# Row halves in turn in a linear-attention mixer, products of ones in three norm waits, and one wait per sum before the first down products

## The chip, the cores and the metric

The kernel runs on one core of one Trainium2 chip. The metric is the device time of one execution in microseconds (us), lower is better. Everything is float32.

## The reference, cut to what matters

Two blocks follow each other on a sequence of 256 tokens with 2048 channels. The first has two layers. Each layer normalises `x`, multiplies it by a wide `w_in`, runs three mixers beside each other (gated linear attention, gated delta rule, differential attention), and multiplies their joined outputs by `w_out`:

```
for l in range(DEPTH):                       # DEPTH = 2
    h = rms_norm(x, norm_w[l]) * (1 + scale) + shift
    (gq, gk, gv, ...) = split(h @ w_in[l])
    o_gla = gla_chunked(...); o_gdn = gated_delta_chunked(...); o_diff = diff_attention(...)
    x = x + gate * (concat([o_gla, o_gdn, o_diff]) @ w_out[l])
```

The first mixer has 4 heads, keys of 64 and values of 128 channels, in chunks of 64 tokens:

```
att = where(causal, einsum('bhncd,bhnsd->bhncs', q_e, k_e), 0.0)
o_intra = einsum('bhncs,bhnsv->bhncv', att, v)
o = o_intra + einsum('bhncd,bhndv->bhncv', q_e, s_prev)     # s_prev: state before each chunk
```

The second block has one layer: norm, `w_in_2`, an RWKV mixer with a convolution and a Fourier mixer, `w_out_2`, then a norm and a feed-forward part, and a last norm:

```
x = x + ga1 * yx
x = x + ga2 * ((silu(h @ w_gate) * (h @ w_up)) @ w_down),   h = modulate(rms_norm(x))
```

## The kernel before, in words

**Dense products.** Activations lie in on-chip memory with channels on the partitions. Weights stream from memory as tiles of 2048 x 256 (2 MB) into a ring of two, later three, slots. In the first block one tile is 32 dense products: a 128x128 weight piece times 128x256 activations. The profile records each float32 product as two matmul records and two weight loads. `dense_to(count)` (L358 on) issues dense products until `count` of the layer's are issued, and waits at each tile's start for its load and for its PSUM bank.

**The order of the first block.** The order on TensorE is written out by hand: the table `steps_between(l)` (L68) says how many dense products of `w_in` go between two steps of the mixers. `step(name)` issues them and then the mixer's small products follow. Before the step `out` there are 20 dense products in layer 0 and 32 in layer 1, and after it, before `rows`, 20 in layer 0 and 32 in layer 1. The counts are absolute: a product issued earlier is not issued again.

**The first mixer on TensorE.** Two heads share a tile of 128 partitions: head `par` = 0 has its 64 key channels on partitions 0 to 63, `par` = 1 on 64 to 127. The scores (L460) are 8 products of 64 rows, 128 weight columns and 128 moving columns, first all of `par` 0, then all of `par` 1. The step `out` (L481 to L497) makes for each `par`, each pair of heads `c` and each half of the tokens `tt` one product of the values with the scores (L489, 128 rows) and then one or two products with a state (L494, 64 rows, 64 moving columns) into the same PSUM region, in all 8 and 12 products. The last one signals `gla_out`, on which ScalarE copies the result.

**The norms.** At the end of the first block's layer 0 (L674 to L682), of layer 1 (L1692 in the second block's program) and after `w_out_2` (L1788 to L1792), TensorE multiplies the squares of `x` by a matrix of ones into a PSUM bank. VectorE, ScalarE and VectorE again turn the sum to a reciprocal root. Then 16 chunks are scaled on VectorE and shifted on ScalarE (`h_ready`, `h_ready_2`), and TensorE's first products wait for them chunk by chunk (L371, L1697, L1777).

**The feed-forward part.** Products of the second block are made with seven instead of eight quarter products (`seven`, L1748). GpSimd makes the sums of the weight quarters (L1582 to L1587, signal `ff_sum`), VectorE the sums of the right side (`right_sums`, L2434 to L2443), and VectorE adds up what comes out. `w_down` has rows for 44 chunks, which are taken in three groups `g` of 16, 16 and 12 chunks. The sums for group 0 are made early; those for groups 1 and 2 follow when the last gate and up products are out of PSUM (L2515 to L2517). Before the first product of each group TensorE waits for `down_t`, which is signalled by the last of the group's four sums. A group of 16 is 7 regions of 16 records each.

Of the kernel before, what the change touches and what calls it, by code (L numbers as in the profile page):

```python
# [14 lines left out]
P = 128  # L15
# [143 lines left out]
PER_TURN = {'load0': 304, 'load1': 304, 'load2': 0, 'tiles_done': 38, 'evac0': 19, 'evac1': 19, 'pair_end': 1, 'vec_done': 48, 'ang_red': 0, 'rope_abs': 0, 'half0_loaded': 256, 'half1_loaded': 256, 'half2_loaded': 128, 'half3_loaded': 128, 'open0_loaded': 0, 'open1_loaded': 0, 'open2_loaded': 0, 'sq_sum': 0, 'late0_loaded': 0, 'late1_loaded': 0, 'in0_loaded': 0, 'in1_loaded': 0, 'aside_used': 0, 'gate_loaded': 16, 'at_rope': 1, 'p_ypre': 1, 'dl_out': 1, 'p_y': 2, 'y_scaled': 3, 'out_stored': 80, 'y_scaled_pool': 2, 'c_loaded': 16, 'cols_loaded': 16, 'const_loaded': 16, 'pos_loaded': 16, 'wsm_loaded': 16, 'wlr_loaded': 16, 'narrow': 1, 'crow_loaded': 0, 'mix_ready': 4, 'ctx_loaded': 16, 'vec_loaded': 32, 'c2_loaded': 16, 'at_rec': 2, 'ff_sum': 372, 'h_scaled': 16, 'h_scaled_2': 32, 'cells_loaded': 16, 'pair_loaded': 32, 'gla_z': 1, 'p_z': 2, 'dl_P0': 6, 'p_P': 10, 'gla_ln': 1, 'p_mask': 8, 'dl_inv': 12, 'p_BRr': 2, 'gla_kt': 1, 'p_tm': 2, 'dl_kb': 1, 'p_streams': 1, 'gla_cum': 1, 'p_akr': 4, 'dl_ug': 1, 'p_bonus': 1, 'gla_exps': 8, 'p_exp': 2, 'dl_z': 1, 'p_strr': 1, 'at_root': 2, 'ff_t': 2, 'c3_loaded': 16, 'rs_copied': 1, 'x_sq': 8, 'x_ssq': 1, 'h_ready': 16, 'lam_prod': 1, 'lam_sum': 1, 'nar_copied': 1, 'nar_T': 1, 'gla_ktT': 1, 'gla_scores': 1, 'dl_glog': 1, 'dl_gcum': 1, 'gla_ktok': 1, 'gla_ds': 1, 'gla_att': 1, 'gla_state': 1, 'gla_out': 1, 'dl_rows': 1, 'dl_sq': 4, 'gla_norm_in': 1, 'dl_ssq': 1, 'dl_rec': 1, 'dl_brow': 2, 'dl_nb': 1, 'dl_kk': 1, 'dl_vs': 2, 'dl_vT': 1, 'dl_aT': 1, 'dl_vtok': 1, 'dl_A': 1, 'dl_kT': 1, 'dl_af': 2, 'dl_x0': 1, 'dl_mT0': 5, 'dl_mT1': 5, 'dl_P1': 6, 'dl_Pc0': 6, 'dl_Y0': 6, 'dl_Pc1': 6, 'dl_Y1': 6, 'dl_v0': 1, 'dl_v0c': 1, 'dl_s1': 1, 'dl_s1c': 1, 'dl_ks': 1, 'dl_r1': 1, 'dl_v1': 1, 'dl_v1c': 1, 'o_sq': 2, 'o_ssq': 2, 'o_rec': 2, 'o_nb': 2, 'at_sq': 2, 'at_ssq': 2, 'o_normed': 1, 'at_nb': 2, 'at_normed': 2, 'at_scores': 8, 'at_max': 8, 'at_a': 4, 'at_aT': 4, 'at_aTc': 4, 'at_out': 4, 'csq_2': 2, 'ssq_2': 4, 'sq_2': 24, 'h_ready_2': 32, 'in_t': 2, 'ft_1': 2, 'at_ms': 2, 'ft_copied': 2, 'ft_2': 1, 'lora_act': 2, 'p_ksq': 1, 'p_kssq': 1, 'mix_ft': 2, 'lam_exp': 1, 'mix_gate': 4, 'dl_ms': 1, 'p_kms': 1, 'dl_dec': 1, 'p_sig': 4, 'gla_zb': 1, 'p_kbig': 1, 'p_kbc': 1, 'p_tokT': 8, 'p_tokc': 8, 'p_AX': 2, 'p_BR': 2, 'gb_copied': 1, 'p_aTc': 2, 'p_xt': 1, 'p_xs': 2, 'p_Pc': 10, 'p_x0': 2, 'p_Y': 10, 'at_exp': 16, 'p_xm': 8, 'p_sub': 10, 'p_bv': 2, 'p_bvc': 2, 'p_u': 2, 'p_uc': 4, 'p_g': 2, 'p_rhs': 2, 'p_kk': 1, 'p_reff': 2, 'p_Zread': 2, 'p_rt': 2, 'p_step': 2, 'p_gs': 12, 'p_state': 12, 'p_yread': 2, 'p_mean': 1, 'dl_outc': 1, 'p_ysq': 1, 'p_var': 1, 'p_bg_read': 1, 'p_vms': 1, 'down_t': 3, 'down_read': 8, 'rs_diag': 1, 'rs_spread': 2, 'c_done': 0, 'act_step': 29, 'x_ms': 1, 'x_root': 1, 'dl_ebeta': 1, 'dl_ln': 1, 'gla_blast': 1, 'dl_gcr': 2, 'dl_eg': 2, 'dl_diff': 1, 'dl_root': 1, 'o_ms': 2, 'o_root': 2, 'c_next': 0, 'act_start': 28, 'c_last': 1, 'ms_2': 4, 'root_2': 4, 'c_scaled': 1, 'ff_first': 77, 'in_conv': 11, 'p_act': 12, 'p_kroot': 1, 'p_krec': 1, 'p_cs': 2, 'p_aT': 2, 'p_yc': 1, 'p_vroot': 1, 'x_new': 16, 'c_again': 1, 'ff_prod': 22, 'ff_silu': 21, 'y_ready': 8, 'dve_start': 427, 'dve_step': 205, 'mod_done': 1, 'p_dve': 17, 'p_ak': 1, 'p_kd': 1, 'p_norm': 1}  # L159
# [55 lines left out]
def first_block(nc, ctx, A, B):  # L215
# [128 lines left out]
    def pe_layer(pe, l):  # L344
# [4 lines left out]
        def done(ins, name):  # L349
            S(name).inc(ins)  # L350
# [105 lines left out]
        for par in range(2):  # L456
            for c in range(2):
                for tt in range(TT):
                    n = 2 * c + tt
                    mm = pe.matmul(PS[:, 4 + par, n * P:(n + 1) * P],  # L460
                                   g_ke[64 * par:64 * par + 64, c, tt * P:(tt + 1) * P],
                                   g_qe[64 * par:64 * par + 64, c, tt * P:(tt + 1) * P], start=True, stop=True)
# [21 lines left out]
        for par in range(2):  # L484
            for c in range(2):
                for tt in range(TT):
                    out = PS[:, 6 + par, c * T + tt * P:c * T + (tt + 1) * P]
                    v = Pj[:, 48 + 2 * c + tt, par * P:(par + 1) * P]
                    mm = pe.matmul(out, v, g_att[:, 4 * par + 2 * c + tt, :], start=True, stop=False, skip_group_check=True)  # L489
                    for half in range(2):  # L490
                        n = 2 * tt + half
                        if n == 0:
                            continue
                        mm = pe.matmul(out[:, 64 * half:64 * half + 64], g_state[64 * par:64 * par + 64, n - 1, c, :],  # L494
                                       g_qe[64 * par:64 * par + 64, c, 64 * n:64 * n + 64], start=False, stop=(half == 1),
                                       skip_group_check=True)
        done(mm, "gla_out")  # L497
# [182 lines left out]
        if l < NL - 1:  # L680
            S("x_ssq").inc(square_sums_next(pe, l, NOUT - 1))

# [632 lines left out]
def second_block(nc, ctx, A, B, out):  # L1315
# [360 lines left out]
    def pe_program(pe):  # L1676
# [3 lines left out]
        def ready(q):  # L1680
            pe.wait_ge(load[SLOT[q]].sem, loaded(q))
            pe.wait_ge(read_sig(q).sem, read(q))
# [9 lines left out]
        done(squares_before(pe, NOUT - 1), "ssq_2")  # L1692
        ready(Q_IN[0])
# [54 lines left out]
        def seven(q, x, t, bank2, first=True, last=True, order=(0, 1, 6, 3, 4, 2, 5)):  # L1748

            n, nk = place[q], chunks_of(q)  # L1750
            side, h = S_[n % 2], nk // 2
            plan = {0: (quarter(q, 0, nk), right(x, 0, 0), 0), 1: (quarter(q, 1, nk), right(x, 1, 0), 0), 6: (quarter(q, 3, nk), t[:, 3], 0),
                    3: (side[:, 0], t[:, 0], 1), 4: (quarter(q, 2, nk), t[:, 2], 2), 2: (side[:, 1], t[:, 1], 3), 5: (side[:, 2], right(x, 1, 1), 4)}
            opened = set()
            for r in order:
                w, m, after = plan[r]
                if after:
                    need(S("ff_sum"), 4 * n + after)
                for k in range(h):
                    mm = pe.matmul(regions(bank2, r), w[:, k * P:(k + 1) * P], m[:, k, :], start=(first and k == 0 and r // 4 not in opened),  # L1760
                                   stop=(last and k == h - 1), skip_group_check=True)
                    opened.add(r // 4)
            mm.then_inc(tiles_done.sem, 1)
# [27 lines left out]
        square_sums(NOUT - 2)  # L1791
        done(square_sums(NOUT - 1), "ssq_2")  # L1792

# [14 lines left out]
        for j in range(NOUT):  # L1808
            if j < 2:
                pe.wait_ge(read_sig(Q_DN[j]).sem, read(Q_DN[j]))  # L1810
            else:
                need(S("down_read"), j - 1)
            for g in range(3):
                q = Q_DN[3 * j + g]
                pe.wait_ge(load[SLOT[q]].sem, loaded(q))
                if j == 0:
                    need(S("down_t"), g + 1)
                seven(q, hid(g), T_dn[g], j % 2, g == 0, g == 2)
# [502 lines left out]
    def dve_program(v):  # L2321
# [112 lines left out]
        def right_sums(x, t, done=None, ks=slice(None)):  # L2434
# [3 lines left out]
            do(v.tensor_tensor(t1, b, a, ALU.subtract))  # L2438
            settle()
            do(v.tensor_tensor(t2, d, t1, ALU.subtract))  # L2440
            do(v.tensor_tensor(t3, d, b, ALU.subtract))
            settle()
            do(v.tensor_tensor(t4, c, t2, ALU.subtract), done)  # L2443
# [55 lines left out]
        for n, q in enumerate(Q_FF):  # L2499
# [10 lines left out]
            if n == 19:  # L2510
# [3 lines left out]
                right_sums(hid(0), T_dn[0], S("down_t"))  # L2514
        settle()  # L2515
        right_sums(hid(1), T_dn[1], S("down_t"))
        right_sums(hid(2), T_dn[2], S("down_t"))  # L2517
# [233 lines left out]
def build(nc, A, out):  # L2751
    with ExitStack() as ctx:
# [4 lines left out]
        def S(name):  # L2757
            if name not in sigs:
# [25 lines left out]
                 load=[S(f"load{i}") for i in range(RING)], spare=spare[:, :], tiles_done=S("tiles_done"), evac=[S("evac0"), S("evac1")])  # L2784
        evac, tiles_done = B["evac"], B["tiles_done"]
# [153 lines left out]
```

## Time and profile before

| | |
|---|---|
| median of 3 runs | 3144.25 us (3142.85 to 3145.92) |
| profiled execution, its own time | 3135.84 us |
| its span in the trace | 3134.0 us |
| TensorE matmul busy | 2995.1 us (96%) |
| TensorE weight load busy | 2702.2 us (86%) |
| VectorE busy | 1604.7 us (51%) |
| GpSimd busy | 1184.2 us (38%) |
| ScalarE busy | 565.1 us (18%) |
| mean granted TensorE clock | 0.986 |
| memory traffic | 583.04 MB, mean 186 GB/s |

The span is the time from the first to the last recorded instruction; the execution's own time lies around it. PE is TensorE's matmul side, PEld its weight loads, DVE is VectorE, ACT ScalarE, POOL GpSimd. A busy PE says only that a matmul is in flight. The granted clock (PEclk) is a share of full speed: 1.00 is 2.4 GHz and 0.50 is 1.2 GHz.

### The profile page before, as it was taken

How to read it: one execution, taken by the hardware profiler on the slowest of the kernel's cores; microseconds unless marked ns; L12 is line 12 of the kernel's file. 1: busy time of each engine (PE TensorE's matmuls, PEld its weight loads, DVE VectorE, ACT ScalarE, POOL GpSimd, SP SyncE). 2: the span in 40 equal slices, each digit the busy share in tenths (PEclk: the TensorE clock that was granted, in tenths of full speed). 3: DMA queues.
4: the chain of work that ended last, by engine and by line, in shares of the span. 5: the costliest groups of instructions: out<-in, count | busy, mean ns of one | idle time of the engine just before them, and what ended most of it. 6: DMA issues, size and time to landing. Idle time of an engine off the chain costs nothing.

```text
span 3134.0 us, 68803 instructions
## 1 busy us (share of the span) xinstructions
PE 2995.1 (96%) x31828; PEld 2702.2 (86%) x31828; DVE 1604.7 (51%) x2262; ACT 565.1 (18%) x1041; POOL 1184.2 (38%) x657
## 2 busy tenths in 40 slices
PE   6999999999999999999998888988999999999998
PEld 5888888878888888687797777777989999999998
DVE  5755564556576313688933677765754131113232
ACT  1122112030210211200003555552110000000000
POOL 0000000100000000253572544443679777777775
PEclk9999999999999999999999999999999999999999
DMA  9954766865355535477741000002656444444442
GB/s 386 424 219 154 275 282 242 343 248 205 145 202 215 201 132 228 182 274 294 270 180 53 7 9 7 9 4 115 251 205 245 169 162 168 180 164 148 175 169 101
DMA packets 54159, 583.04 MB, mean 186 GB/s; under 512 B 6224, under 2 KB 6256, under 8 KB 8048
## 3 DMA queue, kind: packets, MB, share of 16 engines
q1 hardware_dynamic: 37856, 466.11, 39.2%
q0 software_dynamic: 16016, 112.54, 9.2%
q8 instruction: 250, 4.10, 0.5%
q14 instruction: 37, 0.30, 0.0%
HBM read 576.52 MB, written 2.10 MB: 185 GB/s over the span
## 4 chain that ended last, share of the span: by engine, by line
PE 82%; DVE 9%; DMA 4%; issue 3%; ACT 1%; POOL 1%; POOLq 0%; SPq 0%; DVEq 0%
PE PS L1760 28%; PE PS L371 20%; PE PS L671 7%; PE PS L1714 5%; PE PS L368 3%; PE PS L416 2%; DMA ring<-in_w_vec_dram 2%; DVE ring L2350 2%; PE PS L1943 1%; PE PS L1962 1%; DMA ring<-in_w_start_dram 1%; PE PS L1886 1%; PE PS L1697 1%; PE PS L1777 1%; PE PS L1960 1%
## 5 line engine op out<-in xcount | busy, mean ns | idle before, releaser
L371 PE MATMUL PS<-H,ring 128*128 128x256 f32 x2944 | 662.1, 383 | 3.9 <-ACT H L713 3.9
L371 PEld LDWEIGHTS PS<-H,ring 128*128 128x128 f32 x2944 | 557.1, 192 | 88.7 <-issue 13.4
L1760 PE MATMUL PS<-H,ring 128*128 128x128 f32 x3424 | 402.8, 275 | 0.0
L1760 PEld LDWEIGHTS PS<-H,ring 128*128 128x128 f32 x3424 | 392.5, 192 | 0.1
L329 POOL DMA_DIRECT2D ring<-in_w_vec_dram x64 | 33.8, 528 | 869.3 <-DVE ring L927 660.5
L2454 DVE TENSOR_TENSOR W<-W,PS 128x256 f32<-128x256 f32 x58 | 24.4, 421 | 620.9 <-ACT W L2097 620.8
L1760 PE MATMUL PS<-H,W 128*128 128x128 f32 x2624 | 313.4, 275 | 0.0
L1760 PEld LDWEIGHTS PS<-H,W 128*128 128x128 f32 x2624 | 303.1, 192 | 0.0
L1582 POOL TENSOR_TENSOR W<-ring 128x1024 f32<-128x1024 f32 (+1 forms) x74 | 175.0, 2365 | 231.8 <-PE PS L1760 163.6
L671 PE MATMUL PS<-H,ring 128*128 128x256 f32 x1024 | 221.7, 379 | 2.9 <-DVE H L1225 2.9
L671 PEld LDWEIGHTS PS<-H,ring 128*128 128x128 f32 x1024 | 194.4, 190 | 30.0 <-issue 3.7
L1584 POOL TENSOR_TENSOR ring<-ring 128x1024 f32<-128x1024 f32 (+1 forms) x74 | 186.8, 2524 | 5.8
L1585 POOL TENSOR_TENSOR W<-W,ring 128x1024 f32<-128x1024 f32 (+1 forms) x74 | 182.7, 2468 | 0.0
L1587 POOL TENSOR_TENSOR W<-ring,W 128x1024 f32<-128x1024 f32 (+1 forms) x74 | 172.6, 2332 | 5.8
L2190 ACT ACTIVATE ring<-PS 128x512 f32<-128x512 f32 (+2 forms) x248 | 130.0, 571 | 148.9 <-PE PS L1943 59.1
L2097 ACT ACTIVATE W<-PS 128x128 f32<-128x128 f32 (+2 forms) x60 | 17.1, 285 | 763.1 <-PE PS L1760 751.7
L1530 POOL TENSOR_TENSOR ring<-ring,W 128x512 f32<-128x512 f32 x64 | 90.4, 1432 | 168.8 <-PE PS L1943 168.8
L927 DVE SCALAR_TENSOR_TENSOR ring<-ring,H 128x2048 f32<-128x2048 f32 x64 | 145.7, 2287 | 7.2 <-DMA ring<-in_w_vec_dram 6.5
L1714 PE MATMUL PS<-H,ring 128*128 128x128 f32 (+1 forms) x992 | 141.9, 305 | 6.2 <-DVE Pj L2326 3.4
L1714 PEld LDWEIGHTS PS<-H,ring 128*128 128x128 f32 x992 | 133.7, 198 | 13.0 <-issue 4.2
L1760 PE MATMUL PS<-Pj,ring 128*128 128x128 f32 x1184 | 141.4, 277 | 3.3 <-DVE H L2443 3.3
L2350 DVE SCALAR_TENSOR_TENSOR ring<-ring,W 128x2048 f32<-128x2048 f32 x48 | 125.7, 2637 | 31.8 <-DMA ring<-in_w_vec_dram 31.5
(470 smaller groups left out, 4922.9 us busy)
## 6 DMA issues: line engine op xcount, KB each, us to landing
ring<-in_w_second_dram SPq DMA_DIRECT2D x89, 2048.0 KB, 7.8
ring<-in_w_first_dram SPq DMA_DIRECT2D x68, 2048.0 KB, 7.9
ring<-in_w_vec_dram POOLq DMA_DIRECT2D x64, 1024.0 KB, 7.8
ring<-in_w_vec_dram SPq DMA_DIRECT2D x48, 1024.0 KB, 5.0
ring<-in_w_start_dram SPq DMA_DIRECT2D x16, 2048.0 KB, 15.9
Pj<-in_w_aside_dram SPq DMA_DIRECT2D x8, 2048.0 KB, 11.2
H<-in_w_vec_dram POOLq DMA_DIRECT2D x16, 1024.0 KB, 8.5
spare<-in_w_vec_dram POOLq DMA_DIRECT2D x16, 1024.0 KB, 8.2
```

What stands on the lines that cost most here:

```text
L368: mm = pe.matmul(PS[:, t % 2, half * TW:(half + 1) * TW], hT[:, k, half * P:(half + 1) * P], ring[:, t % 2, k, :], start=(k == 0), stop=(k ...
L371: mm = pe.matmul(PS[:, t % 2, half * T:(half + 1) * T], ring[:, t % 2, k, half * P:(half + 1) * P], hT[:, k, :], start=(k == 0), stop=(k = ...
L671: mm = pe.matmul(PS[:, 4 + 2 * (n % 2) + half, 0:T], ring[:, t % 2, k, half * P:(half + 1) * P], hT[:, k, :], start=(k == 0), stop=(k == K ...
L927: return v.scalar_tensor_tensor(out, a, s, b, op0, op1, **kw)
L1582: sums.inc(pool.tensor_tensor(s_[:, 0], quarter(q, 2, nk), quarter(q, 3, nk), ALU.add))
L1584: sums.inc(pool.tensor_tensor(quarter(q, 2, nk), quarter(q, 0, nk), quarter(q, 2, nk), ALU.subtract))
L1585: sums.inc(pool.tensor_tensor(s_[:, 1], s_[:, 0], quarter(q, 0, nk), ALU.subtract))
L1587: sums.inc(pool.tensor_tensor(s_[:, 2], quarter(q, 1, nk), s_[:, 1], ALU.subtract))
L1714: mm = pe.matmul(in_regions(n % 2, wide, r), w[:, k * P:(k + 1) * P], at(m, k), start=(k == 0 and r // per not in opened), stop=(k == 7), ...
L1760: mm = pe.matmul(regions(bank2, r), w[:, k * P:(k + 1) * P], m[:, k, :], start=(first and k == 0 and r // 4 not in opened), stop=(last and ...
L2190: S(name).inc(act.activation(out_, in_, fn, **kw))
L2350: v.scalar_tensor_tensor(w, w, 1.0, crow2[:, 0, :], ALU.mult, ALU.mult, accum_out=mod2[:, i - 64, 0:1]).then_inc(vec_done.sem, 1)
```

## The change

In the scores the loop over `par` becomes the innermost, so that products on partitions 0 to 63 and 64 to 127 alternate. In `out` the same is done, for the values and for the states, and after each of the first three of the four (`c`, `tt`) blocks five dense products are issued. A helper `hold` multiplies ones by ones into a PSUM bank; it is called at four places in the three norm waits. The first down column (j = 0) takes its seven regions in another order and waits for each sum by itself.

```diff
@@ the scores
-        for par in range(2):
-            for c in range(2):
-                for tt in range(TT):
+        for c in range(2):
+            for tt in range(TT):
+                for par in range(2):
@@ the step "out"
-        for par in range(2):
-            for c in range(2):
-                for tt in range(TT):
-                    out = PS[:, 6 + par, c * T + tt * P:c * T + (tt + 1) * P]
+        for c in range(2):
+            for tt in range(TT):
+                out = [PS[:, 6 + par, c * T + tt * P:c * T + (tt + 1) * P] for par in range(2)]
+                for par in range(2):
                     v = Pj[:, 48 + 2 * c + tt, par * P:(par + 1) * P]
-                    mm = pe.matmul(out, v, g_att[:, 4 * par + 2 * c + tt, :], start=True, stop=False, skip_group_check=True)
-                    for half in range(2):
-                        n = 2 * tt + half
-                        if n == 0:
-                            continue
-                        mm = pe.matmul(out[:, 64 * half:64 * half + 64], g_state[64 * par:64 * par + 64, n - 1, c, :],
+                    pe.matmul(out[par], v, g_att[:, 4 * par + 2 * c + tt, :], start=True, stop=False, skip_group_check=True)
+                for n in range(max(2 * tt, 1), 2 * tt + 2):
+                    half = n % 2
+                    for par in range(2):
+                        mm = pe.matmul(out[par][:, 64 * half:64 * half + 64], g_state[64 * par:64 * par + 64, n - 1, c, :],
...
-        done(mm, "gla_out")
+                if (c, tt) == (1, TT - 1):
+                    done(mm, "gla_out")
+                else:
+                    dense_to(issued[0] + 5)
@@ end of layer 0
             S("x_ssq").inc(square_sums_next(pe, l, NOUT - 1))
+            B["hold"](pe, 2, 12)
@@ start of the second block
         done(squares_before(pe, NOUT - 1), "ssq_2")
+        B["hold"](pe, 2, 12)
@@ seven
+                if made is not None and r in (3, 2, 4, 6):
+                    need(S("down_t"), made + (3, 2, 4, 6).index(r) + 1)
@@ before the feed-forward part
         square_sums(NOUT - 2)
+        B["hold"](pe, 5, 6)
         done(square_sums(NOUT - 1), "ssq_2")
+        B["hold"](pe, 5, 12)
@@ the down products
                 if j == 0:
-                    need(S("down_t"), g + 1)
-                seven(q, hid(g), T_dn[g], j % 2, g == 0, g == 2)
+                    seven(q, hid(g), T_dn[g], 0, g == 0, g == 2, (0, 1, 3, 2, 4, 5, 6), 4 * g)
+                else:
+                    seven(q, hid(g), T_dn[g], j % 2, g == 0, g == 2)
@@ right_sums: each of the four sums signals `every` (here down_t), where it is given
+        right_sums(hid(1), T_dn[1], every=S("down_t"))
+        right_sums(hid(2), T_dn[2], every=S("down_t"))
@@ the helper
+        def hold(pe, bank, count):
+            for _ in range(count):
+                pe.matmul(ps[:, bank, 0:T], C("ones"), C("ones").unsqueeze(1).to_broadcast([P, 2, P]), start=True, stop=True)
```

The other uses of `seven` keep the region order (0, 1, 6, 3, 4, 2, 5).

## Rows read from the trace of the kernel before

**Rows 1.** Page, part 4: the chain that ended last, share of the span by engine.
```profile
PE 82%; DVE 9%; DMA 4%; issue 3%; ACT 1%; POOL 1%; POOLq 0%; SPq 0%; DVEq 0%
```

**Rows 2.** Waits of TensorE: who waited for whom, us in total, times, longest us.
```profile
PE PS L371 <- ACT H L713: 3.9, 1, 3.9
...
PE PS L1714 <- DMA ring<-in_w_second_dram: 2.8, 1, 2.8
```

**Rows 3.** Windows: from:to and length us, busy us of five engines, PEclk, DMA share, GB/s.
```profile
217.20:220.90 3.70, 3.70 (x22) 2.91 (x21) 3.70 (x5) 0.00 (x0) 1.02 (x2) 0.99 0.93 321
220.90:227.20 6.30, 6.30 (x22) 4.88 (x21) 5.93 (x6) 0.00 (x0) 1.17 (x4) 0.50 0.99 369
652.60:657.70 5.10, 1.15 (x5) 0.73 (x5) 3.37 (x5) 2.37 (x4) 0.00 (x0) 1.00 1.03 432
657.60:661.20 3.60, 3.52 (x9) 2.84 (x10) 3.60 (x10) 3.60 (x10) 0.00 (x0) 0.53 1.02 437
```

**Rows 4.** Timeline of TensorE around `out`, both layers: start us, us, instruction, records.
```profile
217.46 0.38 PE L489 MATMUL PS<-Pj 128*128 128x128 f32 x2
...
227.17 10.81 PE L371 MATMUL PS<-H,ring 128*128 128x256 f32 x40
237.82 1.02 PE L502 MATMUL PS<-W,con 128*128 128x512 f32 x2
...
755.83 0.38 PE L489 MATMUL PS<-Pj 128*128 128x128 f32 x2
...
759.29 0.49 PE L489 MATMUL PS<-Pj 128*128 128x128 f32 x2
...
764.92 16.75 PE L371 MATMUL PS<-H,ring 128*128 128x256 f32 x64
781.52 1.02 PE L502 MATMUL PS<-W,con 128*128 128x512 f32 x2
```

**Rows 5.** Timeline of TensorE, layer 0: the scores, and products of 32 rows in turn.
```profile
197.61 1.71 PE L460 MATMUL PS<-Pj 64*128 64x128 f32 x16
...
258.64 1.15 PE L392 MATMUL PS<-W,con 32*128 32x256 f32 x16
```

**Rows 6.** Timeline of TensorE at the three norm waits, and an undisturbed L1777.
```profile
652.64 1.13 PE L687 MATMUL PS<-W,con 128*128 128x256 f32 x4 [0.34 <-ACT W L713]
657.68 15.74 PE L371 MATMUL PS<-H,ring 128*128 128x256 f32 x64 [3.91 <-ACT H L713]
...
1270.46 1.13 PE L1615 MATMUL PS<-W,con 128*128 128x256 f32 x4 [0.34 <-ACT W L1630]
1275.49 29.40 PE L1697 MATMUL PS<-H,ring 128*128 128x512 f32 x64 [3.90 <-ACT H L2097]
...
2172.31 13.98 PE L1777 MATMUL PS<-H,ring 128*128 128x256 f32 x64
...
2274.10 1.03 PE L1769 MATMUL PS<-W,con 128*128 128x256 f32 x4
2277.56 1.13 PE L1769 MATMUL PS<-W,con 128*128 128x256 f32 x4 [2.43 <-ACT W L2097]
2282.83 15.56 PE L1777 MATMUL PS<-H,ring 128*128 128x256 f32 x64 [4.15 <-ACT H L2097]
```

**Rows 7.** Timeline of all engines at the first down column, groups 1 and 2.
```profile
2844.80 3.21 POOL L1587 TENSOR_TENSOR W<-ring,W 128x1024 f32<-128x1024 f32 x1
...
2849.13 2.71 DVE L2443 TENSOR_TENSOR H<-Pj,H 128x1024 f32<-128x1024 f32 x1
...
2851.98 5.44 PE L1760 MATMUL PS<-Pj,ring 128*128 128x128 f32 x32 [3.30 <-DVE H L2443]
...
2857.25 1.95 PE L1760 MATMUL PS<-H,ring 128*128 128x128 f32 x16
2859.04 1.95 PE L1760 MATMUL PS<-H,W 128*128 128x128 f32 x16
2859.32 0.96 DVE L2443 TENSOR_TENSOR H<-Pj,H 128x768 f32<-128x768 f32 x1
```

More of the change, by code:

```diff
@@ L1746, in pe_program, with seven @@
         pairs_pe(pe)
-        def seven(q, x, t, bank2, first=True, last=True, order=(0, 1, 6, 3, 4, 2, 5)):
+        def seven(q, x, t, bank2, first=True, last=True, order=(0, 1, 6, 3, 4, 2, 5), made=None):
             n, nk = place[q], chunks_of(q)
@@ L2432, in dve_program, with right_sums @@
             do(v.tensor_tensor(mix[:, 8 + i, :], CX[:, i, :], CB[:, i, :], ALU.mult))
-        def right_sums(x, t, done=None, ks=slice(None)):
+        def right_sums(x, t, done=None, ks=slice(None), every=None):
             a, b, c, d = [right(x, j, s_)[:, ks, :] for j in range(2) for s_ in range(2)]
             t1, t2, t3, t4 = [t[:, n, ks, :] for n in range(4)]
-            do(v.tensor_tensor(t1, b, a, ALU.subtract))
+            do(v.tensor_tensor(t1, b, a, ALU.subtract), every)
             settle()
-            do(v.tensor_tensor(t2, d, t1, ALU.subtract))
-            do(v.tensor_tensor(t3, d, b, ALU.subtract))
+            do(v.tensor_tensor(t2, d, t1, ALU.subtract), every)
+            do(v.tensor_tensor(t3, d, b, ALU.subtract), every)
             settle()
-            do(v.tensor_tensor(t4, c, t2, ALU.subtract), done)
+            do(v.tensor_tensor(t4, c, t2, ALU.subtract), done or every)
         settle()
@@ L2513, in dve_program @@
                 do(v.tensor_tensor(mod2[:, 80:96, 0], mod2[:, 80:96, 0], vc[:, U_BM + 80:U_BM + 96], ALU.add))
-                right_sums(hid(0), T_dn[0], S("down_t"))
+                right_sums(hid(0), T_dn[0], every=S("down_t"))
         settle()
-        right_sums(hid(1), T_dn[1], S("down_t"))
-        right_sums(hid(2), T_dn[2], S("down_t"))
+        right_sums(hid(1), T_dn[1], every=S("down_t"))
+        right_sums(hid(2), T_dn[2], every=S("down_t"))
         for j in range(NOUT):
@@ L2784, in build @@
                  load=[S(f"load{i}") for i in range(RING)], spare=spare[:, :], tiles_done=S("tiles_done"), evac=[S("evac0"), S("evac1")])
+        def hold(pe, bank, count):
+            for _ in range(count):
+                pe.matmul(ps[:, bank, 0:T], C("ones"), C("ones").unsqueeze(1).to_broadcast([P, 2, P]), start=True, stop=True)
+        B["hold"] = hold
         evac, tiles_done = B["evac"], B["tiles_done"]
```

2 lines of the change are left out of this document (1 added, 1 removed).

## The prediction, made before the changed kernel was run

> **What bounds the kernel now.** I read the chain that ended last first: 82% of it is TensorE [rows 1]. So what saves TensorE time counts, unless TensorE then waits for something else. The page shows PE busy nearly everywhere, and busy does not tell fast from slow. So I next cut the places of the change out of the windows view and read the granted clock. The first mixer's `out` in layer 0 begins at full clock (0.99), and from 220.9 us on it has 0.50, that is 1.2 GHz, although TensorE is busy all the time; before the fall it ran only small products of L489 and L494 [rows 3]. The three norm waits show it another way. In the wait itself the clock still stands at 1.00 with TensorE 1.15 us busy out of 5.10, and it is 0.53 in the first 3.6 us of the products behind it [rows 3]. Then the timeline of TensorE gives the prices of both [rows 4, 6], and the waits view together with the timeline those of the down column [rows 2, 7].
>
> Unit prices at full clock. 64 records of 128x256 take 13.98 us where nothing disturbs them, 0.218 us a record, so a dense product (two records) costs 0.437 us [rows 6]. 16 records of 128x128 take 2859.04 - 2857.25 = 1.79 us, 0.112 us each [rows 7].
>
> **The step `out`.** Layer 0: from the first L489 to L502 it is 237.82 - 217.46 = 20.4 us for the mixer's 40 records and 20 dense products (x40) [rows 4]. Layer 1: 781.52 - 755.83 = 25.7 us for the same 40 records and 32 dense products (x64) [rows 4]. The first half of the small products in layer 1 (`par` 0, at full clock) takes 759.29 - 755.83 = 3.46 us [rows 4], so all at full clock would be 6.9 us. At 0.112 us a record, 40 records are 4.5 us. The other 2.4 us I put down to changes between products of 128 rows and of 64: 16 a layer, 0.15 us each.
>
> After the change there are four blocks, each with one change to 64 rows and one back, 8 changes: 1.2 us. The 16 records of values cost 16 x 0.112 = 1.8 us. The 24 of states now alternate between row halves, which the trace does not show in this shape. Nearest are the 16 records of L392, which go round four row groups of 32: 1.15 us, 0.072 each, with twice and more the moving columns, against 1.71 us for the 16 of L460, which stay in one half (0.107 each) [rows 5]. Bounds are half of 0.107 and all of it, 1.3 to 2.6 us; I take 24 x 0.072 = 1.7. Sum: 4.7 us, bounds 4.3 to 5.6.
>
> Does the clock stay up? Five dense products (2.2 us) now stand between blocks of about 1.2 us, so no stretch of only small products reaches the 220.9 - 217.5 = 3.4 us after which it fell [rows 3, 4]. I take it that it stays, and price the other case below. The 15 interleaved dense products are not new, they are taken from the 20 or 32 behind. Layer 0: 4.7 + 20 x 0.437 = 13.4 us, 7.0 less. Layer 1: 4.7 + 32 x 0.437 = 18.7 us, 7.0 less. Together 14.0 us.
>
> What is late next: `gla_out` comes at 217.5 + 4.7 + 6.6 = 228.8 instead of about 227.2 in layer 0, and ScalarE has nothing else queued there (idle 0.00 busy in both windows [rows 3]). The step `rows` comes 7 us sooner; what follows it (ScalarE's exponentials, VectorE's masks, then the sums at `l2`) hangs on `rows` itself with the same 20 dense products beside, so it moves along. VectorE works alone through 5.93 of 6.30 us in the window [rows 3] on sums of weights that no step here waits for, and then on the convolution of the tile ended in `out`; that tile now ends sooner, the convolution starts no later than before. The tile after next is loaded when a tile ends, and a tile still lasts 14 us.
>
> **The scores.** 16 records take 1.71 us a layer; in turn, at L392's price, 1.15 [rows 5]. 0.56 less per layer, 1.1 in all; bounds 0 and 1.7.
>
> On this the Trainium skill has two statements. "TensorEngine Tiling (Array Packing)", Key Properties, says that different tiles load weights and multiply in parallel, and that a change of tiling mode drains the engine. "TensorE: Matmul & The Clock Gate", LDWEIGHTS, gives a weight load as its columns over 1.2 GHz, 107 ns for 128 columns, whatever the rows. The first agrees with L392's 0.072 us; the second alone is L460's 0.107 us and would leave nothing for taking turns.
>
> **Ones in the norm waits.** 12 products of 128x256 are 24 records, 5.23 us at full clock. They are behind the last sum of squares, whose signal they do not delay; behind them in TensorE's queue is the first product of the next stage.
> Wait 1: the four records from 652.64 end their issue at 653.51, the ones at 658.74, the first product had started at 657.68: 1.06 later. Against it, the 64 records behind took 15.74 instead of 13.98: 1.76 us of low clock that goes. Net -0.7 [rows 6].
> Wait 2: 1270.46 + 0.87 + 5.23 = 1276.56 against 1275.49, 1.07 later. 64 records of 512 columns took 29.40 against 2 x 13.98 = 27.96: 1.44 goes. Net -0.4 [rows 6].
> Wait 3: the six ones fill 2274.97 to 2277.59, and the next sum had started at 2277.56. The twelve end at 2277.59 + 0.87 + 5.23 = 2283.69 against 2282.83, 0.86 later. 15.56 - 13.98 = 1.58 goes. Net -0.7 [rows 6].
> Together -1.8 us. Bounds: +3.0 if the clock falls all the same, -4.8 if the start were not delayed at all.
>
> **The down column.** Group 1 waited 3.30 us for its fourth sum, which ended at 2851.84; without the wait it starts at 2848.68. Regions 0 and 1 need no sum, the last region (6) alone needs the fourth, and it starts 6 x 1.79 = 10.7 us later. GpSimd's fourth weight sum for the group ended at 2848.01, before the start [rows 7]. Moreover the first 32 records behind the wait take 2857.25 - 2851.98 = 5.27 us where 3.58 is the price: 1.69 us of low clock, which goes with the wait [rows 7]. Group 2 then starts at 2848.68 + 112 x 0.112 = 2861.2; its last sum on VectorE ends at 2860.28 [rows 7]. So -5.0 us, bounds -3.3 (clock falls elsewhere) and -5.0. The new order in group 0 costs nothing: its weight sums are made a group ahead. The additional signals ride on instructions that are there.
>
> **Sum.** 14.0 + 1.1 + 1.8 + 5.0 = 21.9 us. Against the profiled execution: 3135.84 - 21.9 = 3113.9 us (it is 1.8 us more than its span). The median of the runs is 8.4 us above that execution, and the timed result will be such a median: 3144.25 - 21.9 = 3122.
>
> **Rivals.**
> Weight loads take their 0.107 us each, in turn or not. For it: L460. Against it: L392, at 0.072 [rows 5]. Scores save nothing, the states cost 2.6 instead of 1.7 a layer: 21.9 - 1.1 - 1.8 = 19.0, 3125 us.
> The ones do not keep the clock. For it: 1.5 us and more of idle time is gone, but the waits are filled with one weight matrix, which no row shows. Against it: the sums of squares are the same instruction, and the clock is 1.00 there [rows 3]. +3.0 instead of -1.8: 17.1 saved, 3127 us.
> The clock falls in `out` all the same, since small products still are a third of the stretch. Only 6.9 - 4.7 = 2.2 us a layer remain of 7.0: 12.3 saved, 3132 us.
> The 7.0 us of a layer are given back, where TensorE now meets VectorE's weight sums or a load. For it: VectorE is full in the windows [rows 3], and in the second block TensorE waits 2.8 us for a tile [rows 2], so that there a slack of the other engines is already used up. Against it: that is the only load in the list it waits for besides the start. One layer lost: 15 saved, 3129 us; both: 8 saved, 3136 us.
> Slower: the low clock holds while TensorE multiplies ones and small products. The 12 products then take 10.5 us in a wait; the first product starts 6.3, 6.3 and (with the six) 9.5 us later: +22.1 us in place of -1.8. With the 20.1 us of the other parts intact this ends at +2.0; it gets clearly slower as soon as `out` runs at the low clock too. There the small products cost 9.4 and 20 dense products 17.5: 26.9 against 20.4 in layer 0, about 6 us more in each layer, in all 22.1 + 12.5 - 1.1 - 3.3 = +30, 3174 us. Against it: the clock at full between the sums of squares [rows 3].
>
> **How the numbers follow.** Forecast 0.58; serial weight loads 0.12; ones without effect 0.10; low clock in `out` 0.10; given back 0.07; slower 0.03. About 0.2% (6.3 us) is what a measurement of this kernel tells from no change. All but the last case, and a part of the one before, lie beyond it: faster 0.93, same 0.05, slower 0.02. The forecast alone has 3116 to 3126 (bounds of the states, the scores and the waits). The range must reach to 3132, and below to what the ends on the good side give together (states -0.8, scores -0.6, waits -3.0, the changes of rows in both layers hidden -2.4, the runs' own scatter -1.7): 3113 to 3133.
>
> **What would show it.** In the changed trace the windows over `out` must show the clock near 1.00; from the first L489-like product to `rows` it must be 13.4 and 18.7 us, with blocks of about 1.2 us; the scores' 16 records 1.15 us. In the norm waits 24 records of ones of 0.218 us, the first product 0.9 to 1.1 us later than before against the last sum of squares, and its 64 records 14.0 us. In the down column no wait for VectorE, and 112 records in 12.5 us. I am wrong if these places gain and the end does not (then a new wait shows in TensorE's list), or if the low clock has only moved.

## The result, and the profile after

| | before | after |
|---|---|---|
| median of the runs | 3144.25 us (5 runs, 3139.28 to 3145.92) | 3130.71 us (5 runs, 3129.88 to 3137.98) |
| profiled execution, its span | 3134.0 us | 3128.1 us |
| TensorE matmul busy | 2995.1 us | 2990.7 us |
| mean granted TensorE clock | 0.986 | 0.993 |

The ratio of the times is 0.9971, with an interval of 0.9958 to 0.9984: 9 us of 3144, less than half of the 21.9 us forecast. The medians of the table lie 13.5 us apart, the two profiled executions 5.9 us. The median of before is on the high side: in the three series of runs further down, each on another chip, the kernel before has medians of 3139.86 (25 runs), 3139.49 (22) and 3135.83 us (9). So I go by ratios within one series.

First the places where the change was made. These are the windows of the changed kernel; the columns are those of [rows 3].

```profile
216.60:220.00 3.40, 3.40 (x21) 2.93 (x21) 3.40 (x5) 0.00 (x0) 0.95 (x2) 1.00 0.83 325
220.00:229.70 9.70, 9.70 (x62) 8.39 (x61) 9.18 (x13) 2.06 (x4) 1.69 (x4) 1.00 0.97 389
746.50:757.40 10.90, 10.90 (x72) 9.36 (x70) 9.76 (x14) 0.00 (x0) 1.05 (x2) 1.00 0.88 358
645.50:650.70 5.20, 5.20 (x25) 4.58 (x25) 4.44 (x8) 2.48 (x7) 0.00 (x0) 1.00 1.02 429
650.70:654.30 3.60, 3.60 (x18) 3.17 (x17) 3.60 (x10) 3.60 (x10) 0.00 (x0) 1.00 0.97 410
```

The seventh figure, the granted clock, is 1.00 in every one, where [rows 3] had 0.50 in `out` and 0.53 behind the first norm wait. The 3.6 us behind that wait now hold 18 records instead of 9. The timeline of TensorE after (start, length, instruction, records) gives the sizes:

```profile
197.33 1.16 PE L460 MATMUL PS<-Pj 64*128 64x128 f32 x16
...
216.63 0.61 PE L489 MATMUL PS<-Pj 128*128 128x128 f32 x4
217.17 0.44 PE L493 MATMUL PS<-Pj 64*128 64x64 f32 x4
217.53 2.43 PE L371 MATMUL PS<-H,ring 128*128 128x256 f32 x10
219.80 0.61 PE L489 MATMUL PS<-Pj 128*128 128x128 f32 x4
220.34 0.66 PE L493 MATMUL PS<-Pj 64*128 64x64 f32 x8
220.93 2.43 PE L371 MATMUL PS<-H,ring 128*128 128x256 f32 x10
...
229.75 1.02 PE L504 MATMUL PS<-W,con 128*128 128x512 f32 x2
...
645.54 5.34 PE L2797 MATMUL PS<-con 128*128 128x256 f32 x24
650.72 13.98 PE L371 MATMUL PS<-H,ring 128*128 128x256 f32 x64
...
746.56 0.61 PE L489 MATMUL PS<-Pj 128*128 128x128 f32 x4
...
764.86 1.02 PE L504 MATMUL PS<-W,con 128*128 128x512 f32 x2
...
1259.95 27.63 PE L1701 MATMUL PS<-H,ring 128*128 128x512 f32 x64
...
2283.66 13.98 PE L1783 MATMUL PS<-H,ring 128*128 128x256 f32 x64
...
2845.97 5.52 PE L1766 MATMUL PS<-Pj,ring 128*128 128x128 f32 x48
2851.34 3.74 PE L1766 MATMUL PS<-H,W 128*128 128x128 f32 x32
```

The scores take 1.16 us, against 1.71 before [rows 5]. The blocks of `out` take 217.53 - 216.63 = 0.90 and 220.93 - 219.80 = 1.13 us in turn, 4.1 us a layer. The whole of `out` with its dense products takes 229.75 - 216.63 = 13.1 us in layer 0, against 20.4, and 764.86 - 746.56 = 18.3 us in layer 1, against 25.7 [rows 4]. Behind the waits 64 records take 13.98 us, against 15.74 and 15.56, and those of 512 columns 27.63, against 29.40 [rows 6]. In the down column the wait of 3.30 us [rows 7] is gone.

So all of it was there, and the end had come only 5.9 us sooner. To find the place I laid the two traces side by side: for the same TensorE instruction in both, its start after minus its start before.

| stretch of TensorE's program | lead of after at its end |
|---|---|
| behind layer 0 | 8.1 us |
| behind the first norm wait | 8.7 us |
| behind layer 1's `out` | 16.7 us |
| behind the second norm wait | 17.3 us |
| start of the RWKV mixer's head pairs | 19.9 us |
| **end of the head pairs** | **1.1 us** |
| ahead of the third norm wait | 0.1 us |
| behind the third norm wait | 0.8 us |
| behind the first down column, and at the end | 5.9 us |

The eight head pairs of the RWKV mixer, which the change does not touch, take 18.8 us longer. The window over them, the kernel before first and the changed one second:

```profile
1708.10:2172.30 464.20, 402.01 (x14168) 354.30 (x14169) 325.14 (x592) 243.55 (x431) 196.51 (x164) 0.98 0.04 13
```
```profile
1688.20:2171.20 483.00, 404.13 (x14168) 353.44 (x14169) 324.83 (x592) 244.62 (x431) 194.02 (x164) 0.98 0.04 13
```

The number of records is the same on every engine, the mean clock is the same, TensorE is busy 2.1 us more; the other 16.7 us are idle time. The waits of TensorE in this stretch (who waited for whom, us in total, times, longest us) say of what kind. Before:

```profile
PE PS L1960 <- DVE ring L2550: 11.8, 15, 1.2
PE PS L2002 <- issue: 8.0, 7, 1.5
...
PE PS L1962 <- issue: 3.8, 6, 1.3
```

After, where L1971 is the line that was L1962, and L1969 that was L1960:

```profile
PE PS L1971 <- issue: 17.1, 19, 1.8
PE PS L1969 <- DVE ring L2559: 6.9, 10, 1.4
PE PS L1969 <- issue: 6.5, 6, 1.6
```

The idle time marked "issue", for which the profile shows no instruction that was waited for, adds up to 29.0 us in 37 stalls before and 53.8 us in 63 stalls after, and all of these lie in the head pairs. TensorE's other waits of over 0.15 us in the pairs fall meanwhile from 32.6 to 24.0 us (62.2 us idle in all before, 78.9 after, each counted from the first product of the pairs). One of the stalls in the timeline of TensorE after:

```profile
1884.64 0.25 PE L1969 MATMUL PS<-ring 64*64 64x64 f32 x2
1884.69 0.23 PE L1971 MATMUL PS<-ring 64*64 64x64 f32 x2
1884.70 0.25 PE L1969 MATMUL PS<-ring 64*64 64x64 f32 x2
...
1884.76 0.31 PE L1969 MATMUL PS<-ring 64*64 64x64 f32 x4
1886.88 0.33 PE L1971 MATMUL PS<-ring 64*64 64x64 f32 x4 [1.81 <-issue]
```

What happens there is in the DMA view. From 1884.4 to 1885.8 us, just before and inside the stall, it has these queues (packets, MB, share of 16 engines), and none in the 1.1 us that follow:

```profile
q8 instruction: 1, 0.02, 5.3%
q14 instruction: 1, 0.01, 1.4%
```

Queue q8 brings instructions. Over the whole execution the page has

```profile
q8 instruction: 250, 4.10, 0.5%
```

before, and after

```profile
q8 instruction: 251, 4.11, 0.5%
```

that is 16,384 bytes a packet; 250 and 251 of them stand against TensorE's 64,105 and 64,280 instructions, 256 each. I put each "issue" stall beside the q8 packet that started last before the stall's end. All 63 after end 1.19 to 1.58 us after that packet had landed, and all 37 before 1.24 to 1.61 us. (In the one shown the packet landed at 1885.69 us, the stall ended at 1886.88.) So TensorE stood without instructions, and ran on when a block of 256 had come.

The trace shows this in a second way. I numbered TensorE's recorded instructions, weight loads and its sequencer's included, in the order of their starts. The number of the product that ends a stall, divided by 256, leaves 193 or 194 for each of the 37 stalls before and each of the 63 after. It is the same in the twelve traces further down (195 in three cases), while of TensorE's other waits, 57 to 81 in a trace, none to three fall there. So every "issue" stall lies at the same place of a block of 256.

The rates fit. In the lines ahead of the stall, L1969 comes again every 0.06 us (1884.64, 1884.70) with two records of each line, that is 8 instructions with their weight loads, some 135 in a us: a block lasts 1.9 us. But the shortest time between the starts of two blocks in the pairs is 3.33 us before and 3.39 after, at most 77 instructions in a us (3.26 us, or 79 in a us, is the shortest in any trace of this document). Where such a row of products is long, TensorE must run dry; over all of the pairs the demand is only 112 blocks in 464 us, one in 4.1 us. That the place of the block's end within these rows decides how much of it shows is my reading of this, tested below.

On this the Trainium skill has a rule. "Runtime: NRT & Kernel Launch", Instruction fetch mechanics, says that instructions come in 16 KiB blocks of 256 and that the cost of crossing a boundary is "mostly hidden". The trace agrees with the size of the block (16,384 bytes, 256 instructions), and where TensorE runs small products it disagrees with the second half: 29.0 us were not hidden even before.

The changed kernel has 175 TensorE instructions more. 96 of them, the 24 products of ones in the first two norm waits (a float32 product is two weight loads and two matmuls), come ahead of the head pairs. The reordered scores and outputs add none. So in the changed kernel each instruction of the pairs sits 96 places further on in its block of 256: 19,012 TensorE instructions are recorded ahead of the first product of the pairs before, 19,108 after.

### The profile page after: what moved, and what is told of

It is laid out like the page before. It is cut to its first block, busy times and chain, and to the rows that moved or that the text cites. A ratio compares the mean times of both kernels' runs of the same rounds, so it can differ in the third digit from the quotient of the medians.

```text
span 3128.1 us, 68978 instructions
## 1 busy us (share of the span) xinstructions
PE 2990.7 (96%) x31912; PEld 2699.5 (86%) x31912; DVE 1603.6 (51%) x2262; ACT 566.0 (18%) x1041; POOL 1177.1 (38%) x657
## 4 chain that ended last, share of the span: by engine, by line
PE 90%; DVE 3%; issue 3%; DMA 2%; ACT 1%; POOL 0%; POOLq 0%; SPq 0%; DVEq 0%
PE PS L1766 28%; PE PS L371 20%; PE PS L1718 10%; PE PS L673 7%; PE PS L368 3%; PE PS L416 2%; PE PS L1952 2%; PE PS L1971 1%; PE PS L1969 1%; DMA ring<-in_w_start_dram 1%; PE PS L1895 1%; PE PS L1991 1%; PE PS L1783 1%; PE PS L1690 1%; PE PS L1701 1%
## 5 line engine op out<-in xcount | busy, mean ns | idle before, releaser
L1766 PEld LDWEIGHTS PS<-Pj,ring 128*128 128x128 f32 x1184 | 135.9, 192 | 0.0
```

## The experiments

My theory (A): the place of the pairs' instructions in the blocks sets how often a block comes late; a shift by 256 must give the old state back. The rival (B): the stalls are drawn anew in each execution, or hang on the time at which the pairs begin. Another rival (C) is that a part of the change, such as the different order in `out`, disturbs the pairs by itself.

First both kernels again, unchanged.

> The kernel before, unchanged, profiled once more. Question: how much of the stretch of the eight head pairs (before: from the first L1886 at 1708.1 us to the first L1777 at 2172.3 us, 464.2 us, with 29.0 us of TensorE idle time marked issue) is the same from one execution to the next. Theory A (instruction supply: the idle marked issue depends on where the 256-instruction blocks that the instruction queue brings end in TensorE's program): the stretch comes out at 464 us within 3 us, issue idle at 29 us within 4. Rival B (it is drawn anew in each execution): anything from 462 to 485 us, issue idle 25 to 55 us. Time against the kernel before: none, ratio 1.000.

> The changed kernel, unchanged, profiled once more. Its head pairs took from 1688.2 to 2172.3 us, 484.0 us, with 53.8 us of issue idle in the whole trace. Theory A: again 484 us within 3 us and 54 us of issue idle within 4. Rival B: anything from 462 to 485 us, and then the whole execution is as much shorter. Both: out, norm waits and down column as in the first trace (within 0.1 us). Time against the kernel before by both 9 to 14 us less.

(The window of the first profile of the changed kernel, shown above, ends at 2171.2 us and has 483.0 us, not the 484.0 that this expectation names.)

Then the changed kernel with additional products of ones, 64x64 in row halves in turn, 4 instructions each, in TensorE's wait for a weight tile at 1511 us, ahead of the pairs. They write to a bank that nobody reads. The count is 40, 16, 64, 24, 32, 48 or 56:

```diff
+            if n == 11:
+                pe.wait_ge(read_sig(q).sem, read(q))
+                B["pad"](pe, 40)
             ready(q)
...
+        def pad(pe, count):
+            for i in range(count):
+                h = (slice(0, CH), slice(CH, P))[i % 2]
+                pe.matmul(ps[h, 6, 0:CH], C("ones")[h, 0:CH], C("ones")[h, 0:CH], start=True, stop=True)
```

> The changed kernel with 40 products of ones, 64x64x64, in two halves in turn (160 instructions), put into a wait of TensorE for a weight tile at 1511 us, where it is idle for 5.35 us; they take about 3 us of it and cost nothing. The change had moved the head pairs by 96 instructions in TensorE's program; with 160 more it is 256, a whole block of the instruction queue. Theory A: the pairs are back at 464 us and 29 us of issue idle, and the execution is about 20 us shorter than the changed kernel, 3110 us. Rival B: the pairs take anything from 462 to 485 us, without relation to the padding, and the timed median is that of the changed kernel within 4 us.

> The changed kernel with 16 such products (64 instructions) in the same wait: the pairs stand 160 instructions after where they stood in the kernel before. Theory A: another value for the pairs than 464 and 484 us, the same in every execution; since the pairs differ in their position in the block by 213 instructions from one to the next, most of the difference should average out and the value lie between, 468 to 480 us. Rival B: drawn anew, 462 to 485 us, and the timed median is that of the changed kernel within 4 us.

And the parts of the change by themselves. The mixer alone is the changed kernel without the four calls of `hold` and without the down column's part (cut here):

```diff
-            B["hold"](pe, 2, 12)
...
-        B["hold"](pe, 5, 12)
...
-                if made is not None and r in (3, 2, 4, 6):
-                    need(S("down_t"), made + (3, 2, 4, 6).index(r) + 1)
```

> The kernel before with the first mixer's part of the change alone (scores and out by row halves in turn, dense products between). It issues as many instructions as before, so the head pairs stand where they stood. Theory A (the position of the pairs in TensorE's program sets their instruction stalls): out and the scores gain 7.8 us in each layer as in the changed kernel, 15.5 in all, the pairs stay at 464 to 467 us with 29 to 33 us of issue idle, and the execution is 13 to 17 us shorter than before, 3125. Rival B (the pairs lose whatever TensorE gains ahead of them, because another engine or a load that runs on its own time ends the chain there): the pairs are 10 to 15 us longer and the execution within 4 us of before.

The ones alone is the kernel before with the helper and all four calls:

```diff
+            B["hold"](pe, 2, 12)
...
+        B["hold"](pe, 2, 12)
...
+        B["hold"](pe, 5, 6)
...
+        B["hold"](pe, 5, 12)
```

> The kernel before with the products of ones in the three norm waits alone. Theory A: the waits gain 0.6, 0.7 and 0.7 us as in the changed kernel, the pairs move by 96 instructions and take 483 us with 54 us of issue idle, and the execution is 12 to 20 us longer than before, 3155: slower. Rival B: the pairs lose at most what was gained ahead of them, so nearly nothing: the execution is 2 us shorter or the same.

The down column alone is the kernel before with the signals of `right_sums`, the waits in `seven` and

```diff
-                    need(S("down_t"), g + 1)
-                seven(q, hid(g), T_dn[g], j % 2, g == 0, g == 2)
+                    seven(q, hid(g), T_dn[g], 0, g == 0, g == 2, (0, 1, 3, 2, 4, 5, 6), 4 * g)
+                else:
+                    seven(q, hid(g), T_dn[g], j % 2, g == 0, g == 2)
```

> The kernel before with the down part alone (each sum signals, one wait per sum, region order of the first column). Its instructions come after the head pairs. Both theories: pairs at 464 to 466 us, 5.2 us less at the down column, the execution 5 us shorter, 3135.

Last the shift at more values, the first of them 256 beyond the changed kernel's own.

> The changed kernel with 64 small products of ones (256 instructions, one whole block) in the wait at 1511 us, where 40 of them brought the pairs back to 470 us. Theory A, with a period of 256 instructions: the pairs stand in the blocks as in the changed kernel without padding, 483 us within 4, with 54 to 56 us of issue idle; the execution is 3130 to 3135 us, all the gain of the padding with 40 gone. Rival B (the padding helps by what it does to the clock or to the wait at 1511 us, not by its position): as with 40, 3115 us.

> The changed kernel with 24 small products of ones (96 instructions) in the wait at 1511 us: the head pairs stand 192 instructions after their place in the kernel before. Measured so far: 0 (and 256) instructions 464 to 470 us, 96 (and 352) 482 to 484, 160 477. Theory A (position in the 256-instruction block decides): a value of its own between 465 and 484 us, on the way from 477 back to 467, so 472; execution about 3122. Rival B (only whole blocks and chance): the pairs at 483 as in the changed kernel, 3132.

> The same with 32 products, 224 instructions after the place before. Theory A: near 0 on the other side, 469 us, execution 3118. Rival B: 483 us, 3132.

> The same with 48 products, 288 instructions, which is 32 past the whole block. Theory A: between the 467 us of 0 and the 483 of 96, 472 us; execution 3120. If 0 is not the best place, this or the one with 32 products may be shorter than with 40. Rival B: 483 us, 3132.

> The same with 56 products, 320 instructions, which is 64 past the whole block. Theory A: 478 us, execution 3126. Rival B: 483 us, 3132.

What was measured. The shift is the number of TensorE instructions ahead of the pairs more than in the kernel before. The three columns in the middle are of the profiled execution and of the stretch of the pairs.

| kernel | shift | pairs, us | TensorE idle in them, us | "issue" stalls, us (count) | median, us | ratio to before, interval |
|---|---|---|---|---|---|---|
| before | 0 | 464.2 | 62.2 | 29.0 (37) | 3144.25 | |
| before again | 0 | 465.0 | 66.9 | 33.2 (40) | 3140.59 | 1.0002, 0.9991 to 1.0014 |
| mixer only | 0 | 468.2 | 64.4 | 31.7 (37) | 3127.25 | 0.9962, 0.9948 to 0.9976 |
| down only | 0 | 467.9 | 65.1 | 31.3 (40) | 3135.11 | 0.9984, 0.9973 to 0.9995 |
| ones only | 96 | 481.7 | 78.4 | 52.3 (63) | 3157.8 | 1.0059, 1.0037 to 1.0080 |
| after | 96 | 483.0 | 78.9 | 53.8 (63) | 3130.71 | 0.9971, 0.9958 to 0.9984 |
| after again | 96 | 484.0 | 80.5 | 55.8 (62) | 3134.9 | 0.9987, 0.9977 to 0.9997 |
| pad of 16 | 160 | 477.3 | 79.3 | 59.8 (61) | 3131.69 | 0.9975, 0.9966 to 0.9984 |
| pad of 24 | 192 | 467.9 | 66.5 | 45.6 (55) | 3121.88 | 0.9953, 0.9938 to 0.9967 |
| pad of 32 | 224 | 475.6 | 70.5 | 45.0 (49) | 3115.22 | 0.9939, 0.9915 to 0.9962 |
| pad of 40 | 256 | 470.4 | 65.5 | 32.5 (37) | 3115.01 | 0.9922, 0.9907 to 0.9937 |
| pad of 48 | 288 | 473.9 | 69.7 | 35.1 (44) | 3117.54 | 0.9933, 0.9917 to 0.9950 |
| pad of 56 | 320 | 475.2 | 71.0 | 38.8 (50) | 3125.4 | 0.9964, 0.9951 to 0.9976 |
| pad of 64 | 352 | 482.0 | 78.5 | 54.3 (61) | 3134.63 | 0.9985, 0.9973 to 0.9998 |

Both kernels keep their stalls from execution to execution (33.2 and 55.8 us again), so rival B falls. The two kernels themselves lie closer in this series than I expected: the ratio of 0.9987 is 4 us, not 9 to 14. With a pad of 40 products, 160 instructions *more*, the kernel is 15 to 20 us faster than the changed one (by the ratios 0.9971 and 0.9987 against 0.9922). Its waits in the pairs, where L1974 is the line that was L1962 and L2014 that was L2002:

```profile
PE PS L1972 <- DVE ring L2562: 12.1, 15, 1.2
PE PS L2014 <- issue: 8.4, 7, 1.7
...
PE PS L1974 <- issue: 5.0, 6, 1.6
```

This is the kernel before again, line for line: 11.8 us in 15 waits, 8.0 in 7, 3.8 in 6. With the ones alone in the kernel before, the same list has the changed kernel's line (L1966 is the line that was L1962):

```profile
PE PS L1966 <- issue: 16.1, 19, 2.0
```

and the kernel is slower than before by 18 us, though its norm waits gain just as in the changed one. And with a pad of 64, a shift by 256 beyond the changed kernel's, the stalls are back at 54.3 us in 61. The period of 256 is thus seen at both values (0 and 256, 96 and 352), with kernels that have the other parts and with such that don't. The mixer alone leaves the pairs' stalls as they were (31.7 us in 37), so rival C falls too. The length of the pairs scatters beside this: with the shift at 0 it is 464.2, 465.0, 468.2 and 467.9 us, the last with a change that comes only behind them.

Does the pad gain by something else, by keeping TensorE's clock up through the wait? The timeline of the pad of 40, and behind it one line of the pad of 64:

```profile
1512.57 2.55 PE L2806 MATMUL PS<-con 64*64 64x64 f32 x80 [1.54 <-DVE Pj L2338]
1516.46 7.41 PE L1718 MATMUL PS<-H,ring 128*128 128x128 f32 x64 [1.35 <-DMA ring<-in_w_second_dram]
```
```profile
1518.83 7.41 PE L1718 MATMUL PS<-H,ring 128*128 128x128 f32 x64 [0.98 <-DMA ring<-in_w_second_dram]
```

The pad of 40 ends 1.35 us before the weight tile is there, so it delays nothing. It does keep the clock: the 64 records behind the wait take 7.41 us, against 9.63 in the changed kernel. But the pad of 64 gets the same 7.41 us, and its kernel gains nothing over the changed one. In the profiled executions the pad of 40 is 14.9 us faster than the changed kernel (3113.2 against 3128.1 us), and 12.6 of these lie in the pairs (470.4 against 483.0). The size of the shift decides, for these 12.6 us.

The pad of 16 is no clean case. Its pairs are 5.7 us shorter than those of the changed kernel, but its profiled execution had come to them 8.0 us later, mostly by a longer wait for VectorE at 1499 us, so its end does not tell of the shift alone.

The other values were to show the course between. It is no straight line. A shift of 192 has 45.6 us of "issue" but only 66.5 us idle in all: where blocks come late, TensorE waits less for the other engines, 20.1 us here against 32.6 in the kernel before. So not every microsecond of "issue" makes the pairs longer. By the medians 224, 256 and 288 are all near the best (3115 to 3118 us), 320 is 3125 us, 96 and 160 are the worst. My expectations of the median for the last four hit within 3 us, in part by luck: those of the pairs missed by up to 6.6 us (469 expected and 475.6 measured at 224), and in this series the kernel before too was 4 us faster than in the others. At 256 I had expected 464 us for the pairs and 3110 for the execution; it became 470.4 and 3115. The idle time falls in a step between 160 and 192 for which I have no reason.

## Why the prediction was wrong

**The steps that held.** *The clock in `out`*: 1.00 in both layers as forecast; 13.1 us measured against 13.4, and 18.3 against 18.7. The blocks came out at 4.1 us a layer instead of 4.7, and two prices were somewhat high: by the two kinds of block (8 records in 0.90 us, 12 in 1.13) a record of states costs 0.058 us, not 0.072, and a change between 128 and 64 rows 0.11 us, not 0.15, both as estimates. The dense products cost 0.45 instead of 0.437 us. *The scores*: 1.16 us against 1.15. *The norm waits*: 24 records in 5.34 us, the clock held, net 0.65, 0.66 and 0.71 us against 0.7, 0.4 and 0.7 (the low clock behind the second had cost 29.40 - 27.63 = 1.77 us, not 1.44). *The down column*: 5.2 us against 5.0, and the step gained by itself 4.4 us of the median. The rivals on the weight loads, on the ones and on the low clock in `out` are answered by these rows; none of the three occurred.

On the scores the two statements of the Trainium skill named ahead can now be told apart: "TensorEngine Tiling (Array Packing)", Key Properties, with parallel weight loads of different tiles, agrees with 1.16 us.

**Not forecast, and not of the change.** Of the 19.9 us gained up to the pairs 2.6 come from a stretch at 1498 to 1545 us. Here is TensorE's first product of L1714 before, the same in the second profile of the unchanged kernel, and the weight tile's wait after:

```profile
1518.76 10.22 PE L1714 MATMUL PS<-H,ring 128*128 128x128 f32 x64 [3.38 <-DVE Pj L2326]
```
```profile
1515.42 7.38 PE L1714 MATMUL PS<-H,ring 128*128 128x128 f32 x64
```
```profile
1516.69 9.63 PE L1718 MATMUL PS<-H,ring 128*128 128x128 f32 x64 [5.35 <-DMA ring<-in_w_second_dram]
```

In its second profile the kernel before has no wait of 3.38 us there either, and it gains 2.7 us against its first profile with no change at all. In the second profile of the changed kernel the wait is back (1.49 us), and the gain there is 1.8 us. So these microseconds belong to the execution, and no run shows that the change makes them. The load's wait of 5.35 us, against 2.8 in [rows 2], is the only place where TensorE came to wait longer for a load, as the rival "given back" had it. The lead does not fall below the 17.3 us that it had ahead of it.

**The step that failed** is the sum itself: "14.0 + 1.1 + 1.8 + 5.0 = 21.9 us" adds local gains and lets them all pass through the 464 us of the head pairs as they are. I priced the additional products of ones by the time that they stand in the wait (0.9 to 1.1 us each) and not by what 96 more instructions do to the stream that follows. The chain had 3% "issue" [rows 1], and I did not ask what it was. Cut to the pairs, the chain that ended last has 7.0% of "issue" before and 12.0% after, some 32 and 58 us. A list of the waits marked "issue", 29 us in the pairs, would have shown that TensorE's instructions are a resource here. The term that was missing: +18.8 us in the profiled executions, put at nothing without a reason. In numbers: 19.9 us gained up to the pairs, 18.8 lost in them, 1.0 lost right behind them at the low clock (below), 0.7 gained in the third norm wait and 5.2 in the down column; the end is 5.9 us sooner.

"Given back" was the right outcome under a wrong name. It sought the loss where TensorE meets VectorE or a load, and priced it as one or two layers of `out` (3129 or 3136 us). The measured median of 3130.71 us lies there, and inside the range of 3113 to 3133 us, but that is luck: the mechanism is another, and it would have struck with the ones alone: that kernel is 18 us slower than before. So the edit which I priced at -1.8 us was worth +18 by the median. That was also a way to end on the slower side, and I did not have it. One reading of the recorded range is off too: the bounds of the states, the scores and the waits together give 3118 to 3130 us about the forecast, not 3116 to 3126.

**What stays open.** The parts by themselves come to -12 (mixer), +18 (ones) and -4 us (down), together +2; the whole has -4 to -9 us. Some of the rest may be the clock, which was not tested. In the profile of the changed kernel it is low at the end of the pairs (columns as in [rows 3]):

```profile
2163.10:2173.30 10.20, 8.38 (x59) 6.32 (x56) 4.19 (x10) 0.83 (x2) 0.00 (x0) 0.50 0.93 360
```

The first profile of before has no such stretch there, the second profile of the same kernel has one of the same length at 2163.0 us, and the pad of 48 had 17 us. So it belongs to the execution and not to the change, and single profiles differ by some microseconds through it. What lies between the 470.4 us of the pad of 40 and the 464.2 of before (3.3 us more idle, 2.9 us more busy) I did not part; the kernels with the shift at 0 alone scatter by 4.0 us. When exactly the next block is asked for, why two never start within 3.26 us, and why 192 is so much better than 160, the runs do not tell.

**The better version.** The changed kernel with the pad of 40 products is faster than both: 3115.01 us, 0.9922 of before (0.9907 to 0.9937), some 25 us. Its profiled execution is 20.8 us shorter than that of before (3113.2 against 3134.0): 23.0 gained up to the pairs, 6.2 lost in them, 1.8 lost right behind them, 0.7 gained in the third norm wait and 5.2 in the down column. Of the 23.0 us 5.4 come from the stretch between 1490 us and the pairs, where the unchanged kernel already differs by 2.7 from one profile to the next. So with the blocks back in their old place the gain is near the 21.9 us forecast, though not by its terms alone.

## What to carry to other kernels

Where the engine that bounds a kernel runs many very short instructions, read the waits marked "issue" and the instruction queue in the DMA view, and hold them against each other before an edit is priced. Any edit that adds or removes instructions of that engine ahead of such a stretch shifts its blocks; measure it with a few paddings of harmless instructions in a wait, up to one block (256 here), before judging the edit itself. Otherwise an edit can be thrown out, or kept, for what its instruction count happened to do elsewhere.

## What the runs showed of the hardware that I had not expected

- TensorE can run out of instructions: 29 to 60 us of stalls in the 464 to 484 us of the head pairs, each ending 1.2 to 1.6 us after a block of 16,384 bytes has landed, and each at the same place of 256 in TensorE's numbered instructions.
- Blocks of 256 never started less than 3.26 us apart in the pairs of any trace, 79 instructions in a us; in the row of 64x64 products that is shown TensorE ran some 135 in a us.
- The sum of the stalls depends on where in the blocks of 256 the stretch lies, and repeats after 256: 53.8 us at 96, 54.3 at 352; 29.0 at 0, 32.5 at 256. For the whole kernel that is 15 to 20 us by the ratios, between 96 and 256.
- Adding 160 TensorE instructions to a kernel that TensorE bounds made it faster, by 15 to 20 us.
